# Expert outputs go back to token rows by 0/1 products and additions in SBUF instead of a scatter to DRAM and a read back

### Which function is being tuned?

```python
def hierarchical_moe(x, ...):              # 4 groups of 8 experts, top 1 group, top 2 inside it
    ...
    y = expert_dispatch(xf, expert_ids, gates, w1, w3, w2)

def expert_block(args):                    # one block of token rows, one expert
    xblk, e = args
    hid = jax.nn.silu(xblk @ w1[e]) * (xblk @ w3[e])    # 1024 -> 512
    return hid @ w2[e]                                  # 512 -> 1024

yb = lax.map(expert_block, (xb, block_e)).reshape(P, D) * buf_gate[:, None]
return jnp.zeros((N + 1, D), yb.dtype).at[buf_tok].add(yb)[:N]
```

### What was edited?

After the gate table is set (one more small product in place of the diagonals), the second product of a pair is scaled by the gate and kept in SBUF as a rounded part and a remainder. A 0/1 matrix, made by comparing token numbers, takes the 128 slots of the pair back to 512 token rows: eight chunks of 128x512, two products each, which VectorE adds to `xs` in SBUF. The chunks of one pair run among the products of the next. The scatter, the read back, `diag` and `sums` are gone. The loops over pairs are unrolled. A weight tile now holds one half of the rows of w1 and w3 of one expert (or of w2 of both), loaded by two transfers of 1 MB; tiles rotate over seven places in layer 0 and eight in layer 1, and a place comes free after its own half of the product. Banks of PSUM are given by role.

```diff
-TILE_LAST = (HA, HA, HB, HB, YA, YB)
-TILE_SLOT = (4, 5, 2, 3, 1, 0)
-AHEAD = ((1, 0, 0, 0, 0, 0), (1, 1, 0, 0, 0, 0))
+BX, BT, BHA, BHB, BY0, BY1, BC0, BC1 = range(BANKS)
+CHUNK_BANKS = (BC0, BC1, BY0, BY1, BY0, BY1, BC0, BC1)
+SLOT_ORDER = ((4, 5, 2, 3, AREA_X, 1, 0), (1, 0, AREA_KV, 4, 5, 2, 3, AREA_X))
...
 def _(sp):
-            def load_outputs(l):
-                wait_stored(main[l])
-                rows_of = y_dram[l].rearrange("(t p r) n -> t p (r n)", p=P, r=4)
-                for t in range(TT):
-                    for e in range(2):
-                        cols = slice(e * D, (e + 1) * D)
-                        sp.dma_start(y_pair[t][:, cols], rows_of[t][:, cols]).then_inc(y_landed[t][e], 16)
+            def load_moe(l, place_, j, a, b, signal):
+                first, second = ((w1, a, 8), (w3, a, 8)), ((w1, b, 8), (w3, b, 8))
+                third = ((w2, a, 4), (w2, b, 4))
+                for n, (w, e, k) in enumerate((first, second, third)[j // 2]):
+                    sp.dma_start(place_[:, n * 2048:(n + 1) * 2048], expert_part(w, l, e, k, j % 2)).then_inc(signal, 16)
...
 def _(pe):
+            def hidden(at_, p, b, tile_of):
+                for r in range(2):
+                    at_.wait_drained(pe, "X", p, r)
+                dst = take(at_, "H", p, b)
+                for part in range(2):
+                    w = tile_of(2 * b + part)
+                    for q in range(4):
+                        k = 4 * part + q
+                        for half in range(2):
+                            mm = pe.matmul(dst[half * SLOTS:(half + 1) * SLOTS, :], xgt[:, k, b * SLOTS:(b + 1) * SLOTS],
+                                           w[:, half * 2048 + q * HID:half * 2048 + (q + 1) * HID],
+                                           start=(k == 0), stop=(k == KD - 1))
+                    if part == 0 and not at_.ahead:
+                        mm.then_inc(mid_filled, 1)
+                mm.then_inc(*at_.fills("H", p, b))
...
+            def back_to_tokens(at_, p, ns):
+                for n in ns:
+                    h, t = n // TT, n % TT
+                    if n == 0:
+                        pe.wait_ge(at_.sel_set, at_.done + p + 1)
+                    at_.wait_drained(pe, "Y", p, h)
+                    dst = take(at_, "C", p, n)
+                    stationary = selector[at_.turn(p)][:, 0, t * P:(t + 1) * P]
+                    pe.matmul(dst, stationary, y_hi[:, h, :], start=True, stop=False)
+                    pe.matmul(dst, stationary, y_lo[:, h, :], start=False, stop=True).then_inc(*at_.fills("C", p, n))
...
             def experts(l):
-                with pe.Fori(0, main[l].rounds) as i:
-                    for u in range(2):
-                        pair(main[l], u, i)
+                for p in range(PAIRS):
+                    tile_of = lambda j: main_tile(at_, p, j)
+                    hidden(at_, p, 0, tile_of)
+                    if p == 0:
+                        gate_table(l)
+                    else:
+                        back_to_tokens(at_, p - 1, range(4))
+                    hidden(at_, p, 1, tile_of)
+                    hidden_turned(at_, p, 0)
+                    if p + 1 < PAIRS:
+                        gathered_rows(at_, p + 1, 0)
+                    if p:
+                        back_to_tokens(at_, p - 1, (4, 5))
+                    if p + 1 < PAIRS:
+                        gathered_rows(at_, p + 1, 1)
+                    hidden_turned(at_, p, 1)
+                    if p:
+                        back_to_tokens(at_, p - 1, (6, 7))
+                    expert_out(at_, p, tile_of)
+                back_to_tokens(at_, PAIRS - 1, range(8))
-            def sums(l):
-                ...
...
 def _(act):
+            def gated_high(at_, p, h):
+                at_.wait_filled(act, "Y", p, h)
+                act.activation(y_hi[:, h, :], ps[:, Y_BANKS[h], :], ACT.Copy,
+                               scale=gate_column(at_, p)).then_inc(at_.y_hi_set, 1)
...
 def _(dve):
-                    dve.tensor_copy(ysb[u][b], ps[:, sig.bank(j), :]).then_inc(sig.drained[sig.bank(j)], 1)
+            def select(at_, p):
+                dve.tensor_scalar(selector[at_.turn(p)][:, 0, :], iota_t, token_of[:, bass.ds(p + at_.pair0, 1)], None,
+                                  ALU.is_equal).then_inc(at_.sel_set, 1)
...
+            def gated_low(at_, p, h):
+                dve.wait_ge(at_.y_hi_set, 2 * at_.done + at_.ahead + 2 * p + h + 1)
+                dve.scalar_tensor_tensor(out=y_lo[:, h, :], in0=ps[:, Y_BANKS[h], :], scalar=gate_column(at_, p),
+                                         in1=y_hi[:, h, :].bitcast(F32), op0=ALU.mult, op1=ALU.subtract)\
+                   .then_inc(*at_.drains("Y", p, h))
...
+            def add_rows(at_, p, ns, first=False):
+                for n in ns:
+                    h, t = n // TT, n % TT
+                    acc = xs[:, t, h * HALF:(h + 1) * HALF]
+                    at_.wait_filled(dve, "C", p, n)
+                    if first:
+                        add = dve.scalar_tensor_tensor(out=acc, in0=acc, scalar=ALPHA, in1=ps[:, CHUNK_BANKS[n], :],
+                                                       op0=ALU.mult, op1=ALU.add)
+                    else:
+                        add = dve.tensor_tensor(acc, acc, ps[:, CHUNK_BANKS[n], :], ALU.add)
+                    add.then_inc(*at_.drains("C", p, n))
...
 def _(pool):
-                    pool.indirect_dma_start(y_dram[l], bass.IndirectOffsetOnAxis(ap=store_index[u][b][:, 0:1], axis=0),
-                                            ysb[u][b], None, bounds_check=last_half, oob_is_err=False)\
-                        .then_inc(sig.stored[u][b], 16)
```

More of the change, by code:

```diff
@@ L87, in schedule, with job_at @@
     jobs, stream = {}, []
-    count = [0]
+    uses = [0] * BANKS
+    turn = [0]
+    def job_at(b, *name):
+        jobs[name] = (b, uses[b])
+        uses[b] += 1
     def job(*name):
-        jobs[name] = count[0]
-        count[0] += 1
-        return jobs[name]
+        job_at(turn[0] % BANKS, *name)
+        turn[0] += 1
     def tile(kind, what, l, c, *last):
-        stream.append((kind, (what, l, c), jobs.get(last)))
+        stream.append((kind, (what, l, c), last or None))
     def proj_rows(l, what):
@@ L125, in xt_jobs, with area_free, moe_tiles, moe_jobs @@
                 job("xt", site, t, g)
-    def first_pair(l, js):
+    def area_free(slot, *last):
+        stream.append(("area", slot, last))
+    def moe_tiles(l, p, js):
         for j in js:
-            tile("moe", "moe", l, j)
+            stream.append(("moe", ("moe", l, p, j), None))
+    def moe_jobs(l):
+        def x_jobs(p):
+            for r in range(2):
+                job_at(BX, "X", l, p, r)
+        def chunk_jobs(p, ns):
+            for n in ns:
+                job_at(CHUNK_BANKS[n], "C", l, p, n)
+        x_jobs(0)
+        for p in range(PAIRS):
+            job_at(BHA, "H", l, p, 0)
+            if p == 0:
+                job_at(BC0, "gate_table", l)
+            else:
+                chunk_jobs(p - 1, range(4))
+            job_at(BHB, "H", l, p, 1)
+            if p + 1 < PAIRS:
+                x_jobs(p + 1)
+            if p:
+                chunk_jobs(p - 1, range(4, 8))
+            for b in range(2):
+                job_at(BT, "T", l, p, b)
+            for h in range(2):
+                job_at(Y_BANKS[h], "Y", l, p, h)
+        chunk_jobs(PAIRS - 1, range(8))
     for l in range(DEPTH):
@@ L187, in schedule @@
             v_tile(1, 1)
-            tile("ahead", "ahead", l, 0, "route", l, TT - 1)
-            first_pair(l, (4, 5))
-        else:
[L192 to L199, removed]
-        for t in range(TT):
-            for c in range(2):
-                job("sum", l, t, c)
+            moe_tiles(l, 0, (4, 5))
+        else:
+            moe_tiles(l, 0, range(PAIR_TILES))
+        for p in range(1, PAIRS):
+            moe_tiles(l, p, range(PAIR_TILES))
+        moe_jobs(l)
+        stream.append(("rest", ("rest", l), None))
         if l + 1 < DEPTH:
@@ L205, in schedule, with place_tiles @@
     return jobs, stream
-def place_tiles(jobs, stream):
-    uses, release = [0] * RING, [None] * RING
-    tile_slots, splits, moe_uses = {}, {}, {}
+def place_tiles(stream):
+    landed, release = [0] * (RING + 2), [None] * (RING + 2)
+    tile_slots, splits = {}, {}
     raws = 0
     for kind, name, last in stream:
-        if kind in ("split", "whole"):
+        if kind == "rest":
+            continue
+        if kind == "area":
+            release[name] = ("filled", last)
+            continue
+        if kind == "moe":
+            l, p, j = name[1:]
+            slot = SLOT_ORDER[l][(PAIR_TILES * p + j) % len(SLOT_ORDER[l])]
+            free = release[slot]
+            landed[slot] += 32
+            if j % 2 == 0:
+                release[slot] = ("mid", MID_FILLS * (PAIRS * l + p) + j // 2 + 1)
+            else:
```

(203 more changed lines are left out.)

373 lines of the change are left out of this document (143 added, 230 removed).

### What does the profiler show before the change?

The page is one execution under the profiler, slowest core; times in us unless marked ns, Lnnn a source line. Parts: engine busy times, 40 slices in busy tenths (PEclk is TensorE's granted clock), DMA queues, the critical chain, the costliest instruction groups (busy, mean ns, idle before and its releaser), DMA issues. The chain is left out here.

```text
span 1787.2 us, 17295 instructions
## 1 busy us (share of the span) xinstructions
PE 1532.7 (86%) x6864; PEld 888.5 (50%) x6864; DVE 510.0 (29%) x789; ACT 335.2 (19%) x496; POOL 174.4 (10%) x290
## 2 busy tenths in 40 slices
PE   7999999998887887878889998997688787787886
PEld 5879877843332332323368877866333233332332
DVE  4566435231111111111255265354311111111114
ACT  4223441011011011101131212321111011011100
POOL 3000000021011010101100000001111111010100
PEclk9999999999899999999989999997799999999998
DMA  9225311769999999999732223126599999999973
GB/s 290 97 71 188 119 47 48 294 226 421 427 428 426 428 427 425 426 425 399 279 139 95 94 95 118 47 95 258 219 427 427 427 429 427 426 424 428 419 312 146
DMA packets 75729, 506.76 MB, mean 284 GB/s; under 512 B 10862, under 2 KB 10942, under 8 KB 51104
## 3 DMA queue, kind: packets, MB, share of 16 engines
q1 hardware_dynamic: 61552, 477.12, 65.3%
q0 software_dynamic: 14128, 28.96, 4.7%
HBM read 501.83 MB, written 23.07 MB: 294 GB/s over the span
## 5 line engine op out<-in xcount | busy, mean ns | idle before, releaser
L957 PE MATMUL ps<-ring,area_b 128*64 128x512 f32 x1664 | 441.6, 653 | 121.8 <-issue 98.9
L957 PEld LDWEIGHTS ps<-ring,area_b 128*64 128x64 f32 x1664 | 152.7, 150 | 357.4 <-issue 345.8
L975 PE MATMUL ps<-ring,area_a 128*64 128x512 f32 x1024 | 233.9, 597 | 35.3 <-issue 26.3
L1590 DVE TENSOR_TENSOR area_a<-area_a,ps 64x512 f32<-64x512 f32 x64 | 67.0, 1046 | 645.2 <-ACT area_a L1191 645.2
L975 PEld LDWEIGHTS ps<-ring,area_a 128*64 128x64 f32 x1024 | 77.5, 136 | 144.0 <-issue 132.8
L1294 DVE TENSOR_TENSOR w_lo<-ring,w_hi 128x2048 fp32r<-128x2048 f32 x50 | 112.4, 2287 | 126.6 <-ACT w_hi L1082 126.5
L1191 ACT ACTIVATE area_a<-ps 64x512 f32<-64x512 f32 x64 | 37.8, 590 | 575.7 <-PE ps L957 575.7
L957 PE MATMUL ps<-area_x,area_b 128*64 128x512 f32 x256 | 115.9, 607 | 17.5 <-ACT area_b L1187 13.4
L1082 ACT ACTIVATE w_hi<-ring 128x2048 fp32r<-128x2048 f32 x50 | 93.0, 1910 | 119.8 <-PE ps L683 105.7
L683 PE MATMUL ps<-x_hi,w_hi 128*128 128x512 f32 x384 | 98.4, 400 | 2.6 <-issue 2.6
L683 PE MATMUL ps<-x_hi,w_lo 128*128 128x512 f32 x384 | 95.1, 390 | 0.0
(11 more groups left out here) (214 smaller groups left out, 1594.6 us busy)
## 6 DMA issues: line engine op xcount, KB each, us to landing
ring<-in_w_dram SPq DMA_DIRECT2D x168, 2048.0 KB, 21.3
area_x<-in_w_dram SPq DMA_DIRECT2D x16, 2048.0 KB, 17.9
area_kv<-in_w_dram SPq DMA_DIRECT2D x8, 2048.0 KB, 22.8
ring<-in_w_in_odd_dram SPq DMA_DIRECT2D x6, 2048.0 KB, 8.5
ring<-in_wk_x_dram SPq DMA_DIRECT2D x4, 2048.0 KB, 7.6
ring<-in_wv_x_dram SPq DMA_DIRECT2D x4, 2048.0 KB, 7.9
ring<-in_wq_x_dram SPq DMA_DIRECT2D x4, 2048.0 KB, 7.7
ring<-in_wo_x_dram SPq DMA_DIRECT2D x4, 2048.0 KB, 7.7
```

The source lines that it names most:

```text
L957: mm = pe.matmul(dst[half * SLOTS:(half + 1) * SLOTS, :], xgt[:, k, b * SLOTS:(b + 1) * SLOTS], ws[half][:, k, :], start=(k == 0), stop=(k ...
L975: mm = pe.matmul(dst[half * SLOTS:(half + 1) * SLOTS, :], hidt[b][:, q, :], w[:, q, half * HALF:(half + 1) * HALF], start=(q == 0), stop=( ...
L1590: dve.tensor_tensor(hid[b].rearrange("s (q p) -> s p q", q=4), silu_sb[b].rearrange("s (p q) -> s p q", q=4), ps[SLOTS:P, sig.bank(j), :]. ...
```

### How fast was the old version?

| what | value |
| --- | --- |
| time, median of 3 | 1786.77 us |
| span of the profiled execution | 1787.2 us |
| TensorE busy | 1532.7 us (86%) |
| VectorE busy | 510.0 us (29%) |
| ScalarE busy | 335.2 us (19%) |
| GpSimd busy | 174.4 us (10%) |
| bytes moved by DMA | 506.76 MB |

### Did it help?

Run time went down by 2.6%.

The changed kernel takes 1741.47 us (median of 4 runs, 1737.71 to 1743.01) against 1786.92 us before (4 runs, 1784.99 to 1789.95): 45.5 us less, ratio 0.9743, 95% interval 0.9728 to 0.9758.

The account below looks back on a forecast made before the run. The prediction took the DMA engines to bound each expert stage. Its terms, 20 + 8 + 10 + 8 - 2 = 44 us less, gave 1743 us, range 1722 to 1772.

Parts of the forecast that it names:

- scatter out of the full stream: Expert stages: removing result stores, about 4.2 MB a layer at 427 GB/s, saves 10 us a layer, 20 us in all.
- tiles land in the order of use, rotating places: Expert weight stream: smaller end hole saves about 8 us over both layers; shorter TensorE work after last weights saves 10.
- no read back and `sums`, layer norm from SBUF: From last output matmul to first statistics: 11.8 us becomes about 8, 4 us a layer less, 8 in the sum.
- routing, gate table: Routing: the gate table adds about 1 us, entered as -2 in the summed gain.
- That the DMA engines are the bound: Each expert stage: DMA share 1.01 at 426 GB/s from 520 to 780 us, TensorE busy 210 of 260 us.
- The first step that failed: Expert weight stream: removed stores, 4.2 MB a layer, were counted at 427 GB/s, giving 10 us a layer.
- the size of the tail: Store, read back and sums after the last output matmul: 11.8 us becomes about 8, 4 us a layer less.
- The step on TensorE's backlog: After the last weights: one output half remains, 4 us instead of 12; 8 us a layer less, 5 counted.
- The step before it: Stream's end, share 0.36 in 1710 to 1720: late-freed slots; halves and rotation shrink the hole, about 8 us over both layers.
- The added products: TensorE in expert stages: 16 products add 4.1 us a pair, 24 to about 28, still below about 30 us of DMA.
- The rival: Expert stages: clock, 0.94, falls in weight waits; TensorE needs 32 us a pair, about 1810 us; slower given 0.09.

### Why was the prediction right in its total and wrong in two of its terms?

The forecast was 1743 us, in the range 1722 to 1772; measured were 1741.47 us, 45.5 us less than before. The main cause is that DMA engines with no time to spare bound both expert stages, and the change takes bytes out of their stream and brings TensorE's last work closer to its end: the scatter's bytes are worth 18 us, order, places and early freeing together 20.5 us, and the shorter way behind the last products 13.5 us, from which the new cut of the loads takes 12.3 us away. No single part carries it all:

| part | forecast | measured | how |
| --- | --- | --- | --- |
| scatter out of the full stream | 20 | 18 | taken out of the kernel before: -18.3; put into the changed one: +18.4 |
| tiles land in the order of use, rotating places | 18, with the next row | 16.1 | old places and order put back, against late freeing alone |
| a place comes free at half a product | with the row above | 4.4 | freed at the end of the product |
| no read back and `sums`, layer norm from SBUF | 8 | 13.5 | last silu to the end of the layer norm in the traces, 6.1 and 7.5 |
| loads of 1 MB with 8 KB rows | 0 | -12.3 | loads of 2 MB with 16 KB rows |
| routing, gate table | -2 | +0.3 | end of the layer norm of layer 0 to the first silu of layer 1: 370.5 before, 370.2 after |
| not isolated | | 5 | what is left of 45.5 |

The rows are not quite independent: with the old places and order the first statistics of layer 0 also come 3.1 us later after the last silu, which the row on the layer norm counts too. So 5 to 8 us are not isolated; the finer cut of the tiles and the unrolled program were not tried alone.

That the DMA engines are the bound was right: their share is 1.01 in the middle of the stage before and after. That the scatter's 4.2 MB a layer cost about their bytes over the stream's rate, forecast as 10 us a layer, was right at 9 us: with the scatter moving nothing the kernel before takes 18.3 us less, and a store of that size put into the changed kernel costs 18.4 us.

The first step that failed is the one that left the stream's rate at 427 GB/s. In the middle of the stage it fell from 426 to 420, and this is the way in which the loads are cut: with each tile one whole matrix, loaded by one transfer of 2 MB with 16 KB per partition, the rate is 427 again and the time 1729.18 us, 12.3 us less than the changed kernel. The stores are not the reason, since the kernel before without them still ran at 426. The Trainium skill, "DMA: Bandwidth & Descriptors", section "Rules for kernel authors", advises 128 partitions and at least 1 MiB per DMA for maximum bandwidth. The changed kernel keeps to that, and the trace shows 1.6 per cent still to be had above it. Whether it is the size of a transfer or the 8 KB in a row was not tried apart.

The second is the size of the tail, forecast at 4 us a layer and measured at 6.1 and 7.5. From the last output product to the first statistics it gave 4.9 us in layer 1, near the forecast 4; the output products end 1.2 us later behind the last silu; and from the first statistics to the end it takes 3.8 us less (24.0 to 20.2 us), a term that was missing. A wait for `sums` of 1.7 us is in it, and 1.7 us between VectorE's last instruction and the end whose cause stays open. Errors of -12 and +5.5, with 2.5 us more from places and order, 2 us too much taken off for the routing, 2 us too much counted for the scatter and 5 us that no run isolates, nearly cancel; the agreement within 2 us is partly luck.

The step on TensorE's backlog was right in direction and near in size: the last output product ended 12.6 us after the last weights and now ends 6.5 us after them. The changed kernel with every place freed only at the end of its product takes 1745.90 us; with the old places and load order put back as well it takes 1761.99 us, 16.1 us more, and the last output product ends 13.4 us after the last weights again.

The step before it put the hole in the stream down to places that came free late, and expected tiles by halves and rotating places together to shrink it. The cause is so: in the kernel before the stream stands still until a product has ended at 1717.0, and then starts again (stretch, its length, PE, PEld, DVE, ACT, POOL busy, granted clock, DMA share, GB/s):

```profile
1716.00:1718.00 2.00, 1.44 (x12) 0.49 (x8) 0.34 (x1) 0.86 (x2) 0.00 (x0) 1.00 0.00 0
1718.00:1720.00 2.00, 2.00 (x10) 0.72 (x12) 0.71 (x1) 0.00 (x0) 0.00 (x0) 1.00 1.05 270
```

Of the cure the rotating places are not needed: the changed kernel with the old places and order has fixed places that come free at the end of a product, and no hole (share 0.98 in both windows ahead of the last bytes; 0.36 before). What it keeps of the change is the finer cut, the unrolled program and the 0/1 products, and which of these closed the hole was not tried apart. The traces point to the cut: before, the product at the hole waited 4.7 us for two whole matrices and then took 9.8 us; with the finer cut its halves waited 1.4 and 1.2 us and took 3.65 us each.

The added products were rightly forecast to fit: with them TensorE needs 26.9 us a pair (forecast about 28) where the weights take 30.5 us. But the room is less than these two numbers say, since TensorE must also work off the tiles that are loaded when the stage begins; over a stage it is 2.2 to 2.6 us a pair. With 16 more products a pair the kernel takes 1786.80 us, 45.3 us more: TensorE then needs 30.5 us a pair, ends about 30 us behind the last weights, and the whole gain is gone.

The rival, a granted clock that falls in the waits for weights, went the other way: it rose from 0.94 to 1.00 in the middle of the stage. Before, TensorE waited for both matrices of a product, and after a wait of 4.7 us the next product ran at 1.2 GHz for its first part (granted clock 0.50 from 1706 on); the profile of the kernel before, around its hole:

```profile
1706.00:1708.00 2.00, 0.82 (x2) 0.32 (x4) 0.00 (x0) 0.00 (x0) 0.00 (x0) 0.50 0.85 361
```

```profile
1707.18 9.82 PE L957 MATMUL ps<-ring,area_b 128*64 128x512 f32 x32 [4.72 <-issue]
```

Now it waits for one tile at a time, 2.2 us at most, and each half of a product takes 3.65 us. The Trainium skill, "TensorE: Matmul & The Clock Gate", section "HAM oscillation — how this bites in real kernels", describes this pattern, DMA waits for the next slice of an operand that put the clock back before every block, and restructuring the loop as a cure; by that, the trace agrees, 9.82 us for 32 matmuls after the long wait and two times 3.65 us after short ones. How much of the gain the clock is worth was not tried: in the middle of the stage the stream is the bound in both kernels, while at the hole the product ran 2.7 us longer and the stream waited for its end.

### What carries over to other kernels?

Where a stage is bound by a full DMA stream, count every byte in it, stores of intermediates too, at the stream's rate, and keep the shape of the large loads while the rest is changed: halving 2 MB transfers with 16 KB rows cost 12.3 us, as much as a quarter of the gain. Load tiles in the order in which they are used up to the last one, since the work left on the compute engine when the last bytes land is paid in full (6.5 us here, 13.4 with the old order and places). Judge the room for added compute by the mean pace over the whole stage, the first pairs that run from loaded tiles included (29.1 and 29.5 us here), not by the pace of the weights (30.5).

### What was not expected of the hardware?

The rate of a stream whose DMA share reads 1.01 in every case was 426 to 427 GB/s with transfers of 2 MB and 16 KB per partition, with or without scattered stores in it, and 420 to 421 GB/s with 1 MB and 8 KB. The share alone does not show such a loss; bytes per second do.

TensorE's granted clock stayed at 1.00 with waits of 1.2 and 2.2 us between blocks of 3.65 us, and dropped to 0.50 in the longer waits of the kernel before: after the 4.72 us ahead of its hole 32 matmuls took 9.82 us, after one of 3.36 us 8.78 us, and after one of 2.82 us the usual 7.09. One wait of 2.34 us was followed by 8.78 us as well, so the length of the last wait alone does not decide it.
